# Normalising both heads of an attention step behind their own scores, ahead of the merge and of selection steps

**Trace summary.** How to read it: one execution, slowest core, us unless ns; L and a number is a source line. 1 busy time by engine, 2 the same in 40 slices (tenths; PEclk the granted TensorE clock), 3 DMA queues, 4 the chain that set the end, 5 groups by cost and what they waited for, 6 DMA issues and landing times.

```text
span 2008.4 us, 32189 instructions
## 1 busy us (share of the span) xinstructions
PE 1957.3 (97%) x13220; PEld 1550.1 (77%) x13220; DVE 1100.3 (55%) x1827; ACT 794.9 (40%) x1304; POOL 794.7 (40%) x617
## 2 busy tenths in 40 slices
PE   7999999999999999999999999999999999999997
PEld 6788887766677888888877878777676788888886
DVE  8786756888743322222487666389886342222223
ACT  6443613345353432332354354234545444332323
POOL 3432513433334444444444133244332444444442
PEclk9999999999999999999999999999999999999999
DMA  6220212321322333233332111123122233323322
GB/s 236 84 70 29 64 44 63 97 61 43 126 74 78 119 96 95 95 100 99 95 126 84 40 41 61 54 75 94 53 86 82 74 94 95 95 95 96 104 95 74
DMA packets 52066, 170.05 MB, mean 85 GB/s; under 512 B 5824, under 2 KB 14144, under 8 KB 51280
## 3 DMA queue, kind: packets, MB, share of 16 engines
q1 hardware_dynamic: 50928, 163.97, 25.5%
q0 software_dynamic: 992, 4.02, 0.6%
HBM read 160.88 MB, written 7.08 MB: 84 GB/s over the span
## 4 chain that ended last, share of the span: by engine, by line
PE 84%; DVE 11%; ACT 2%; issue 1%; DMA 0%; POOL 0%; ACTq 0%; SPq 0%; DVEq 0%
PE bank_a L513 12%; PE bank_a L514 12%; PE bank_a L519 12%; PE bank_v L519 7%; PE bank_v L513 7%; PE bank_v L514 7%; PE bank_v L671 3%; DVE arena L2061 1%; DVE arena L1576 1%; DVE m L2059 1%; PE bank_a L821 1%; PE bank_f L604 1%; DVE mg L1582 1%; PE bank_v L590 1%; DVE mg L1751 1%
## 5 line engine op out<-in xcount | busy, mean ns | idle before, releaser
L478 POOL TENSOR_TENSOR w_lo<-ring,w_hi 128x512 fp32r<-128x512 f32 x536 | 733.2, 1389 | 879.2 <-ACT w_hi L1225 870.3
L513 PE MATMUL bank_a<-h_hi,w_hi 128*128 128x512 f32 x1296 | 518.0, 400 | 0.0
L514 PE MATMUL bank_a<-h_lo,w_hi 128*128 128x512 f32 x1296 | 505.2, 390 | 0.0
L1225 ACT ACTIVATE w_hi<-ring 128x1024 fp32r<-128x1024 f32 x268 | 281.6, 1051 | 222.9 <-DVE arena L2194 212.4
L519 PE MATMUL bank_a<-h_hi,w_lo 128*128 128x512 f32 x1296 | 320.4, 389 | 0.0
L513 PEld LDWEIGHTS bank_a<-h_hi,w_hi 128*128 128x128 f32 x1296 | 243.2, 188 | 67.6 <-issue 16.7
L514 PEld LDWEIGHTS bank_a<-h_lo,w_hi 128*128 128x128 f32 x1296 | 243.4, 188 | 54.6 <-issue 5.3
L519 PEld LDWEIGHTS bank_a<-h_hi,w_lo 128*128 128x128 f32 x1296 | 243.1, 188 | 50.5
L513 PE MATMUL bank_v<-parts,w_hi 128*128 128x512 f32 x640 | 250.5, 391 | 2.7 <-DVE parts L2163 2.7
L514 PE MATMUL bank_v<-parts,w_hi 128*128 128x512 f32 x640 | 249.1, 389 | 0.0
L1576 DVE TENSOR_TENSOR sg<-bank_v,sg 128x512 f32<-128x512 f32 x112 | 77.4, 691 | 295.9 <-PE bank_v L519 239.4
(11 more groups left out here) (305 smaller groups left out, 2710.8 us busy)
## 6 DMA issues: line engine op xcount, KB each, us to landing
ring<-in_w SPq DMA_DIRECT2D x268, 512.0 KB, 3.5
out_ring<-in_w SPq DMA_DIRECT2D x64, 128.0 KB, 3.5
x_dram<-arena SPq DMA_DIRECT2D x2, 2048.0 KB, 9.0
arena<-x_dram SPq DMA_DIRECT2D x2, 2048.0 KB, 9.2
arena<-in_x SPq DMA_DIRECT2D x2, 1024.0 KB, 9.0
out_x<-arena SPq DMA_DIRECT2D x4, 512.0 KB, 4.0
consts<-in_const SPq DMA_DIRECT2D x1, 1253.0 KB, 13.3
arena<-tabs POOLq DMA_DIRECT2D x2, 512.0 KB, 3.9
```

Source lines behind the costliest of these rows:

```text
L478: ins = nc.gpsimd.tensor_tensor(w_lo[:, g % SPLIT, ks, :], raw, w_hi[:, g % SPLIT, ks, :].bitcast(F32), ALU.subtract)
L513: mm(b[:], w_hi[:, s, k, :], hi[:, k, :], start=k == 0, stop=False)
L514: mm(b[:], w_hi[:, s, k, :], lo[:, k, :], start=False, stop=False)
L1225: act_fn(w_hi[:, g % SPLIT, :, :], ring[:, g % RING, :, :], ACT.Copy).then_inc(S["split_hi"], 1)
```

**Starting point.**

- Median of 3 runs: 2008.43 us (2008.21 to 2009.43)
- Profiled execution: time, span: 2010.22 us, 2008.4 us
- Mean granted TensorE clock: 0.993
- TensorE matmul busy: 1957.3 us (97%)
- VectorE busy: 1100.3 us (55%)
- ScalarE busy: 794.9 us (40%)
- GpSimd busy: 794.7 us (40%)
- First attention, layer 0: about 450 to 491 us of the span
- Second attention, layer 0: about 531 to 572 us of the span

**Task.**

```python
def causal_block_attention(q, k, v, scale):      # branch B (MLA)
    def block(i):
        start = i * Q_BLOCK
        qb = lax.dynamic_slice_in_dim(q, start, Q_BLOCK, axis=1)
        sc = jnp.einsum('bqhd,bkhd->bhqk', qb, k, preferred_element_type=F32) * scale
        q_pos = start + jnp.arange(Q_BLOCK)
        sc = jnp.where(key_pos[None, :] <= q_pos[:, None], sc, NEG_INF)
        pr = jax.nn.softmax(sc, axis=-1)
        return jnp.einsum('bhqk,bkhd->bqhd', pr.astype(v.dtype), v)
...
def dsa_mixer(p, rope_idx, rope_att):            # branch D
    ...
        _, sel = lax.top_k(score, n_sel)
        valid = sel <= q_pos[None, :, None]
    ...
        sc = jnp.where(valid[:, :, None, :], sc, NEG_INF)
        pr = jax.nn.softmax(sc, axis=-1)
...
def reference(...):
    for l in range(DEPTH):
        ...
        merged = g_a * y_a + g_b * y_b + g_c * y_c + g_d * y_d
        x = x + merged @ w_o[l]
```

**Patch.** In VectorE's attention loop, a step normalised the step before it. Now even steps normalise nothing, and each odd step, once it has taken its own scores, normalises the step before it and itself, both ahead of `spare`. The number of instructions, their operands and the other engines' programs stay as they were.

```diff
@@ -1781,8 +1781,7 @@
                         v.tensor_tensor_reduce(V["ss"][:, i % 4, 0:n], b[:, 0:n], bias(qt), -scale, 3e38, ADD, ALU.min,
                                                att[:, 0, i % 4:i % 4 + 1]).then_inc(S[x + "_ss"], 1)
                         reached(x + "_ss")
-                    if i >= 1:
-                        j = i - 1
+                    for j in (i - 1, i) if i % 2 else ():
                         n = (steps[j][0] + 1) * P
                         e_ = V["ss"][:, j % 4, 0:n]
                         dve.wait_ge(S[x + "_p"], at(l, x + "_p", j + 1))
```

**Effect.** The edit cost 0.59% of the run time.

The changed kernel takes 2019.55 us (median of 3 runs, 2019.35 to 2022.65) against 2008.43 us before: a ratio of 1.0059, 95% interval 1.0041 to 1.0077. It is slower by about 11 us. The profiled execution has a span of 2017.5 us against 2008.4.

The account below looks back on a forecast made before the run. TensorE was taken to bound the kernel (97% busy). Per layer, plus 2 to 5 us in the first attention and minus 1 to 4 in the second, likeliest plus 1; two layers, plus 2: 2010.5 us, range 2004 to 2017.

Parts of the forecast that it names:

- the waits at steps 7 and 13: First attention: VectorE waits for the odd head's exponential ahead of selection; step 7's, behind a 1.07 us weight copy, ended at 466.1.
- What the change was to remove: Second attention: TensorE's 2.97 us wait ahead of head 1's transpose goes; an estimated 2 us comes back at the next two waits.
- bare exponential in each other pair: First attention, pairs other than those of steps 7 and 13: VectorE waits 0.4 to 0.7 us for an exponential.
- the scores of step 14: First attention: these scores were to start about 3 us later than 482.63.
- The other hope: Strongest way to the other side: scores 1 us earlier hide the step 7 and 13 stall, clock stays up; about 2003 us.
- The transposes of step 14: First attention: the transpose behind step 14's scores, at 485.5 before, was to come 2 to 2.5 us later.
- plus 2 to 5 us a layer: First attention: the estimated loss for each layer, from VectorE's later scores, TensorE's idling and a possible clock drop.
- The second attention's gain: Second attention: a gain of 1 us, or about 4 us where the clock stays up.
- the likeliest sum: Both attentions of a layer: plus 2 to 5, minus 1 to 4, likeliest plus 1 us; two layers, plus 2.
- The clock in the first attention: First attention near step 14: TensorE idling 3 us or more may drop its clock, for up to 2.7 us more.

**Why the prediction was wrong: the waits at steps 7 and 13 were seen and their sum was not.**

The kernel became slower by 11 us (2008.43 to 2019.55), where 2010.5 us was forecast, in a range of 2004 to 2017.

**The main cause.** At steps 7 and 13 of the first attention VectorE now waits for the exponential of the head whose scores it has just finished. ScalarE runs its program in order and has a gate copy, two short copies of results and one to three weight copies in front of that exponential, so VectorE stood still for 2.58 and 2.15 us. The selection pieces of those steps, which used to run in that time, moved behind it, and with them everything that VectorE does until the second attention. With these two places left out of the change the kernel took 2009.82 us; with the change made there alone it took 2019.24 us. With the odd head normalised behind the selection instead of ahead of it, it took 2010.01 us. With ScalarE taking these exponentials ahead of its copies, in the first attention, the changed kernel took 2013.06 us and the unchanged one 2012.52, so the loss of 11 us shrank to 0.5 us. In the first attention itself 5.7 us a layer shrank to 2.7 and 1.0 us; what is left there is offset by a gain in the second attention, where the clock stayed up in the trace.

**What the change was to remove: right.** Head 1's transpose was said to lose its wait of 2.97 us in the second attention, with about 2 us of it coming back at the next scores and at head 2. Both new waits came, 2.13 and 0.55 us long. The second attention was said to gain 1 us, or about 4 with the clock kept up. It gained 0.4 and 1.1 us in the two layers; with the change in the second attention alone it gained 3.0 and 2.6 us, against a trace of the kernel before in which both second attentions ran at a low clock for a while. By its median that kernel, 2006.33 us, gained 2.1 to 2.4 us in all. Within the full change the granted clock fell to 0.50 behind the idle time, in the other run it stayed at 1.00. Idle time of much the same length did the one and not the other, so a gain that hangs on the clock had to stay a chance, as it was put.

**The step that failed: how late VectorE comes.** The prediction named the waits at steps 7 and 13, and 0.4 to 0.7 us of bare exponential in each other pair, and then put the scores of step 14 about 3 us later. They came 6.0 us later (482.63 to 488.62). Its own terms add up to more than 3. In the trace of the kernel before, VectorE is through with the head of step 6 at 463.3 and the exponential of step 7 ends at 466.1; with the head of step 12 it is through at 477.6, and the exponential of step 13 ends at 479.8:

```profile
463.30 0.55 DVE L2059 MAX8 m<-arena 128x8 f32<-128x384 f32 x1
...
477.63 0.42 DVE L1579 TENSOR_SCALAR arena<-arena,m 128x384 f32<-128x384 f32 x1
...
479.06 0.72 ACT L1266 ACTIVATE arena<-arena,att 128x512 f32<-128x512 f32 x1
```

By these rows the two waits are an estimated 2.8 and 2.2 us. The five other pairs up to there add 2.0 to 3.5 us by the prediction's figure, and 2.0 us of idle time that VectorE already had in the same stretch go off: 5 to 6.5 us. The runs showed 2.58 and 2.15 us, and 3.6 us elsewhere up to step 14, 8.3 us of waiting in all; less the 2.0 us, 6.3 us are left. The operations themselves took as long as before in sum, within 0.2 us, though single ones changed: the merge that now stands behind head 1 had one operation of 1.71 us where it had taken 0.69, and in this stretch three operations that had taken 1.33 to 1.51 us took 0.36 to 0.56 us.

```profile
454.38 0.69 DVE L1751 TENSOR_TENSOR mg<-mg,sg 128x512 f32<-128x512 f32 x1
...
454.66 1.71 DVE L1751 TENSOR_TENSOR mg<-mg,sg 128x512 f32<-128x512 f32 x1
```

The first row is of the kernel before, the second of the changed one, where GpSimd worked on its weights from 454.53 on. The Trainium skill, "GPSIMD Engine Reference", section "Specifications", says that GpSimd shares its SBUF interfaces with VectorE and contends with operations that have two SBUF inputs; the slow addition has two such inputs, and the trace agrees, though no run here isolated it. The other hope, that scores 1 us earlier would hide the waits, did not come true: the scores behind that merge waited 0.46 us for their bank, and head 2's transpose came 0.5 us earlier.

**What followed from that step.** The transposes of step 14 were put 2 to 2.5 us later; they came 5.6 us later (485.46 to 491.04). The first attention was put at plus 2 to 5 us a layer, the upper end only with a lost clock; it lost 5.7 and 5.6 us. The second attention's gain, put at 1 to 4 us a layer, came in at or below its lower end (0.4 and 1.1 us). So the likeliest sum of plus 1 a layer became plus 4.9, mostly by the first term.

**The clock in the first attention: it fell, and was not the price of the full change.** The prediction gave up to 2.7 us for it. TensorE idled 2.06 us ahead of 481.85, for a gate copy that ScalarE makes behind the exponential of step 12, and the windows of 481 to 486 us show granted clocks of 0.63 and 0.70. But VectorE took the scores of step 14 without waiting for them, and TensorE then waited 1.01 us for VectorE, so the slower matmuls were hidden. With the change at steps 7 and 13 alone the clock stood at 1.00 in these windows, and the kernel took 2019.24 us all the same. That run shows the other case too: its clock fell to 0.50 at 492 us behind 2.69 us of idle time, and that attention took 44.5 us, where the one of layer 1, at a clock of 1.00 behind the same idle time, took 43.1. The Trainium skill, "Perfetto Trace Analysis", section "Matmul Optimizations", says that TensorE scales its power with its use, so that matmuls should run back to back. The trace agrees that the clock falls behind idle time, but not behind all of it; what it costs is decided by who is waited for there.

**What stays open.** With ScalarE's queue out of the way the first attention still lost 2.7 us in layer 0 and 1.0 us in layer 1. The 1.7 us between the layers stand beside a fall of the granted clock to 0.57, which only layer 0 had. How the 1.0 us divides between bare exponentials and contention with GpSimd was not measured. The unchanged kernel with ScalarE's altered order is 1.6 to 1.7 us slower in each first attention than the kernel before, and some of the change's cost may be hidden in that.

**What to carry to other kernels.**

Before an in-order engine is made to wait for a result earlier, read in the trace of the old kernel when that result comes: the time from the scores of step 7 to the end of their exponential was 3 us there already, and the selection pieces that ran beside it were there to be seen. Whatever stands behind the new wait is delayed by it, so put a wait behind independent work and not ahead of it, and look at the producer's own queue for the steps where something else comes first. Then add the waits up one by one, and subtract only idle time that the old trace shows in the same stretch.

**What the runs showed that had not been expected.**

Moving a gate copy and the weight copies behind one exponential, twice in each first attention, on ScalarE, an engine busy 40% of the time, cost the unchanged kernel about 3 us (2012.52 against 2009.69 us), since the gate copy also frees a bank that TensorE writes next: 2.6 us of new waits in one attention.

The same idle time of TensorE of about 2 us ahead of the third pair's scores in the second attention (2.13 us in both) was followed by a granted clock of 0.50 with the full change and of 1.00 with the change in the second attention alone. Within one execution, of the changed kernel with the exponentials first, 1.56 us of idle time in layer 0 was followed by 0.57 and 1.58 us at the same place in layer 1 by 1.00; the first attentions took 44.0 and 42.3 us. So a trace of one execution can be 1 to 2 us off in a stage for the clock alone, and a gain of that size has to be read from the medians as well.
